# The up projection of the first block as seven block products instead of eight, with the mixed rows kept in DRAM

## The diff under test

Pairs 0 and 1 are multiplied as before. For pairs 2 to 21 the product of a pair is taken as a two-by-two block product. The rows of blocks of the weights are gate and value, their columns the two halves of the inner dimension. The blocks of the activations are the two halves of the inner dimension by the two halves of the tokens. Seven block products (A11, A12, S1 to S3, A22, S4; the form with shared sums) of 4 slices and 3 matmuls replace eight. Sums of weight blocks (S1 to S4) are made by GpSimd for each pair, sums of activation blocks (T1 to T4) once by VectorE. ScalarE rounds seven weight blocks for each pair and copies three partial results out of PSUM (snap), and VectorE adds them back in three joins. Three of the seven low parts are VectorE's, four are GpSimd's. The loops over pairs are written out instead of running as hardware loops. Since the new tiles need room in SBUF, each mixed tile but the last two is stored in DRAM (mid_d, 512 KB each) and all 20 come back in five DMAs, issued by SyncE, and the down projection takes its steps in another order.

```diff
--- before.py
+++ after.py
...
+def up_order(first, last):
+
+    order = []
+    for n in range(first, last):
+        if n == first:
+            order += [(n, "A11"), (n, "A12"), (n, "S2")]
+        else:
+            order += [(n, "S2"), (n, "A12")]
+        order += [(n, "S1"), (n, "S3")]
+        if n + 1 < last:
+            order.append((n + 1, "A11"))
+        order += [(n, "A22"), (n, "S4")]
+    return order
...
+        T1 = alloc(m, ctx, "turned_1", [P, 2, HK, NH], F32R)
         Z = alloc(m, ctx, "z", [P, 2, T])
-        s = up
-        RAW = RAW[:].rearrange("p c (k n) -> p c k n", k=KT)
-        ev = MID[:, 2 * TT:2 * TT + 2].rearrange("p a (b t) -> p (a b) t", b=2)
-        raw_in = [s.raw0, s.raw1]
+        alloc(m, ctx, "mid_staged", [P, 2, T])
+        ST = MID[:, FT - 16:FT - 14]
+        T2, T3 = (alloc(m, ctx, n, [P, 2, HK, NH], F32R) for n in ("turned_2", "turned_3"))
+        HH, HL = (alloc(m, ctx, n, [P, KT, T], F32R) for n in ("h_high", "h_low"))
+        RING = alloc(m, ctx, "up_parts", [P, 7, KT, P], F32R)
+        S = alloc(m, ctx, "weight_sums", [P, 4, NH])
+        SN = alloc(m, ctx, "partial", [P, 2, NH])
+        PARTS = alloc(m, ctx, "first_parts", [P, 2, 2, NH], F32R)
+        SU = alloc(m, ctx, "partial_2", [P, NH])
+        RAWB = alloc(m, ctx, "up_raw_odd", [P, 2, D])
...
+        SLOT = {"A11": 4, "S2": 5, "A12": 6, "S1": 0, "S3": 1, "A22": 2, "S4": 3}
+        part = lambda kind, low: RING[:, SLOT[kind], HK * low:HK * (low + 1)]
...
+        moving = {"A11": B(0, 0), "A12": B(HK, 0), "S2": of(T2), "S1": of(T1), "S3": of(T3), "A22": B(0, 1),
+                  "S4": B(HK, 1)}
+        turned_of = {"T1": of(T1), "T2": of(T2), "T3": of(T3), "T4": B(0, 1)}
+        bank_of = lambda n, kind: 4 * (n % 2) + {"A12": 0, "S1": 1, "S4": 1}.get(kind, 2)
...
+        def times(dve, i):
+            dve.wait_ge(s.silu, i + 1)
+            dve.wait_ge(s.free, 2 * i + 2)
+            if i >= 2:
+                dve.wait_ge(stored[i % 2], 16 * (i // 2))
+            nc.vector.tensor_tensor(ST[:, i % 2], Z[:, 0], Z[:, 1], ALU.mult).then_inc(s.mid, 1)
...
+            def store(i):
+                sp.wait_ge(s.mid, i + 1)
+                sp.dma_start(mid_d[i], ST[:, i % 2]).then_inc(stored[i % 2], 16)
+
+            sp.wait_ge(up.split, 4)
+            load(2)
+            store(0)
+            sp.wait_ge(s.tlo_dve, 3 * HK)
+            load(3)
+            for n in range(FIRST, FT):
+                if n - 1 < FT - 2:
+                    if n > 1:
+                        store(n - 1)
+                if n + 2 < FT:
+                    sp.wait_ge(s.low_dve, dve_at[n, "A22"])
+                    sp.wait_ge(s.low_pool, pool_at[n, "A12"])
+                    sp.wait_ge(s.add, sum_at[n, "S4"])
+                    load(n + 2)
+                if n == FT - 2:
+                    for q, i in enumerate((FT - 2, 0)):
+                        sp.dma_start(first_raw[:, q], t.w_down[i * P:(i + 1) * P, 0:NH]).then_inc(first_loaded[q], 16)
+            for i in range(2):
+                sp.wait_ge(stored[i], 16 * (FT // 2 - 1))
+            for i, (kind, row) in enumerate((("S2", 8), ("S1", 0), ("S3", 12))):
+                products_done(sp, FT - 1, kind)
+                sp.dma_start(MID[:, row:row + HK], mid_d[HK * i:HK * (i + 1)].rearrange("q p t -> p q t")
+                             ).then_inc(mid_in[i], 16)
...
+            def three_sums(n):
+                raw_ready(pool, n)
+                if n > FIRST:
+                    pool.wait_ge(s.low_pool, pool_at[n - 1, "S3"])
+                add(n, 1, source(n, "A21"), source(n, "A22"), ALU.add)
+                pool.wait_ge(s.add, sum_at[n, "S1"])
+                add(n, 2, S[:, 0], source(n, "A11"), ALU.subtract)
+                add(n, 3, source(n, "A11"), source(n, "A21"), ALU.subtract)
+
+            def fourth_sum(n):
+                if n > FIRST:
+                    pool.wait_ge(s.low_dve, dve_at[n - 1, "S4"])
+                pool.wait_ge(s.add, sum_at[n, "S2"])
+                add(n, 4, source(n, "A12"), S[:, 1], ALU.subtract)
...
+            for n in range(FIRST, FT):
+                three_sums(n)
+                if n == FIRST:
+                    fourth_sum(n)
+                low(n, "S2")
+                low(n, "A12")
+                if n > FIRST:
+                    fourth_sum(n)
+                low(n, "S1")
+                low(n, "S3")
...
+            for n, kind in order:
+                low_ready(pe, n, kind)
+                if kind == "A11":
+                    pe.wait_ge(s.free, 2 * (n - 2) + 2)
+                elif kind == "S2":
+                    pe.wait_ge(s.snap, snap_at[n, "1"])
+                    if n == FIRST:
+                        pe.wait_ge(s.tlo_dve, HK)
+                elif kind == "S1" and n == FIRST:
+                    pe.wait_ge(s.tlo_dve, 2 * HK)
+                elif kind == "S3":
+                    pe.wait_ge(s.snap, snap_at[n, "V"])
+                    if n == FIRST:
+                        pe.wait_ge(s.tlo_pool, HK)
+                elif kind == "A22":
+                    pe.wait_ge(s.snap, snap_at[n, "U"])
+                    if n == FIRST:
+                        pe.wait_ge(s.tlo_dve, 3 * HK)
+                elif kind == "S4":
+                    pe.wait_ge(s.joined, join_at[n, "22"])
+                for k in range(HK):
+                    for a, b in ((0, 0), (0, 1), (1, 0)):
+                        last = pe.matmul(PS[:, bank_of(n, kind), :], part(kind, a)[:, k], moving[kind](b, k),
+                                         start=kind in ("A11", "A12", "S1") and k == 0 and a == 0 and b == 0,
+                                         stop=kind in ("A12", "A22", "S4") and k == HK - 1 and a == 1, skip_group_check=True)
+                last.then_inc(s.prod, 1)
...
+            for n in range(FIRST, FT):
+                first_tap(act, n - 1, 0)
+                first_tap(act, n - 1, 1)
+                snap(n, "V")
+                if n + 1 < FT:
+                    cast(n + 1, "A11")
+                silu(act, n - 1)
+                cast(n, "A22")
+                cast(n, "S4")
+                snap(n, "U")
+                if n + 1 < FT:
+                    cast(n + 1, "S2")
+                    cast(n + 1, "A12")
+                    snap(n + 1, "1")
+                    cast(n + 1, "S1")
+                    cast(n + 1, "S3")
...
+            def join(n, which):
+                base = 4 * (n % 2)
+                if which == "11":
+                    products_done(dve, n, "A12")
+                    dve.wait_ge(s.snap, snap_at[n, "1"])
+                    v.tensor_tensor(PS[:, base, :], PS[:, base, :], SN[:, 0], ALU.add).then_inc(s.joined, 1)
+                elif which == "22":
+                    products_done(dve, n, "S1")
+                    dve.wait_ge(s.snap, snap_at[n, "U"])
+                    v.tensor_tensor(PS[:, base + 3, :], PS[:, base + 1, :], SU[:], ALU.add).then_inc(s.joined, 1)
...
+            dve.wait_ge(h.s.free, 2 * KT)
+            for k in range(HK):
+                h.low_done(dve, k)
+                v.tensor_tensor(held["T1"](k), kept(KT + k), kept(k), ALU.subtract).then_inc(s.turned, 1)
+            for k in range(HK):
+                h.low_done(dve, KT + k)
+                h.low_done(dve, KT + HK + k)
+                dve.wait_ge(s.turned, k + 1)
+                v.tensor_tensor(held["T3"](k), kept(KT + HK + k), kept(KT + k), ALU.subtract).then_inc(s.turned, 1)
+            for k in range(HK):
+                dve.wait_ge(s.turned, HK + k + 1)
+                v.tensor_tensor(held["T2"](k), kept(KT + HK + k), held["T1"](k), ALU.subtract).then_inc(s.turned, 1)
+            for k in range(HK):
+                h.low_done(dve, HK + k)
+                dve.wait_ge(s.turned, 2 * HK + k + 1)
+                v.tensor_tensor(held["T4"](k), held["T4"](k), held["T2"](k), ALU.subtract).then_inc(s.turned, 1)
+            turned_low("T2", 0)
+            taps(dve, 0, 0)
+            taps(dve, 0, 1)
+            turned_low("T1", 2)
+            times(dve, 0)
+            low(FIRST, "A11")
+            turned_low("T4", 3)
+            for n in range(FIRST, FT):
+                if n > FIRST:
+                    join_last(dve, n - 1)
+                taps(dve, n - 1, 0)
+                taps(dve, n - 1, 1)
+                join(n, "11")
+                if n + 1 < FT:
+                    low(n + 1, "A11")
+                times(dve, n - 1)
+                low(n, "A22")
+                low(n, "S4")
+                join(n, "22")
...
+DOWN_FIRST = [FT - 2, 0, 1, 2, 3, FT - 1] + list(range(4, FT - 2))
+DOWN_SECOND = [4, 5, 6, 7, FT - 4, FT - 3, FT - 2, FT - 1, 0, 1, 2, 3] + list(range(8, FT - 4))
...
+            sp.dma_start(MID[:, 16:FT], mid_d[12:FT - 4].rearrange("q p t -> p q t")).then_inc(s.mid_in3, 16)
...
+                if i == 6:
+                    sp.wait_ge(late.mid, FT)
```

(216 more changed lines are left out.)

84 lines of the change are left out of this document (51 added, 33 removed).

## The program it belongs to

```python
def channel_mix(h, w_up, ffn_dw_w, ffn_dw_b, w_down):
    z = causal_dwconv(h @ w_up, ffn_dw_w, ffn_dw_b)
    z_gate, z_val = jnp.split(z, 2, axis=-1)
    return (jax.nn.silu(z_gate) * z_val) @ w_down
```

## The kernel as it stood

| what | before |
|---|---|
| time, median of 3 (lowest to highest) | 3128.11 us (3127.43 to 3129.99) |
| the profiled execution: its own time, its span | 3126.41 us, 3124.6 us |
| TensorE (PE) busy | 2990.6 us, 96% |
| VectorE (DVE) busy | 1565.6 us, 50% |
| ScalarE (ACT) busy | 1134.7 us, 36% |
| GpSimd (POOL) busy | 968.4 us, 31% |
| mean granted TensorE clock, share of full | 0.983 |
| DMA, mean over the span | 97 GB/s, 304.42 MB |
| pairs 1 to 21 of the up projection on TensorE | first matmul starts at 753.2 us, the last at 1209.9 us, 2016 matmuls |

### One profiled run, no edit

The page is one execution under the profiler, slowest core; times in us unless marked ns, Lnnn a source line. Parts: engine busy times, 40 slices in busy tenths (PEclk is TensorE's granted clock), DMA queues, the critical chain, the costliest instruction groups (busy, mean ns, idle before and its releaser), DMA issues. The chain is left out here.

```text
span 3124.6 us, 50334 instructions
## 1 busy us (share of the span) xinstructions
PE 2990.6 (96%) x21202; PEld 2374.3 (76%) x21202; DVE 1565.6 (50%) x2328; ACT 1134.7 (36%) x1946; POOL 968.4 (31%) x596
## 2 busy tenths in 40 slices
PE   6999788899999999999999999999999999999998
PEld 4887277787888887887877777777778777777777
DVE  3999855555222233345025434288541344434885
ACT  3011433353222222133134344476322344446753
POOL 3442013113333333332333333242223333331421
PEclk8999899999999999999999999999999999999999
DMA  5111500041111111122213123476531122136754
GB/s 219 48 50 48 207 4 4 21 157 37 51 47 47 47 47 48 51 101 98 68 49 88 48 75 88 142 281 201 182 119 55 41 81 81 48 102 225 266 175 150
DMA packets 282668, 304.42 MB, mean 97 GB/s; under 512 B 11456, under 2 KB 235072, under 8 KB 277984
## 3 DMA queue, kind: packets, MB, share of 16 engines
q1 hardware_dynamic: 215232, 240.53, 23.8%
q10 hardware_dynamic: 67232, 60.96, 6.1%
HBM read 244.69 MB, written 54.66 MB: 96 GB/s over the span
## 5 line engine op out<-in xcount | busy, mean ns | idle before, releaser
L2361 PE MATMUL PS<-x_high_sb,w_high_sb 128*128 128x512 f32 x1296 | 519.3, 401 | 0.0
L2361 PE MATMUL PS<-x_low_sb,w_high_sb 128*128 128x512 f32 x1296 | 506.0, 390 | 0.0
L2361 PE MATMUL PS<-x_high_sb,w_low_sb 128*128 128x512 f32 x1296 | 505.2, 390 | 0.0
L2361 PEld LDWEIGHTS PS<-x_high_sb,w_high_sb 128*128 128x128 f32 x1296 | 243.3, 188 | 71.5 <-issue 23.8
L2361 PEld LDWEIGHTS PS<-x_high_sb,w_low_sb 128*128 128x128 f32 x1296 | 243.3, 188 | 53.1
L2361 PEld LDWEIGHTS PS<-x_low_sb,w_high_sb 128*128 128x128 f32 x1296 | 243.7, 188 | 46.7
L2613 DVE CUSTOM_DVE_ANT_0 scores_sb<-PS,attn_raw_sb,sinks_sb 128x256 f32<-128x256 f32 (+1 forms) x256 | 104.4, 463 | 334.6 <-PE PS L2379 334.6
L1749 DVE SCALAR_TENSOR_TENSOR z_sb<-PS,cols_sb,z_sb 128x1023 f32<-128x1023 f32 x88 | 112.7, 1282 | 313.8 <-ACT z_sb L1735 307.8
L378 PE MATMUL PS<-h_high_sb,up_high_sb 128*128 128x512 f32 x672 | 261.4, 389 | 0.0
L378 PE MATMUL PS<-h_low_sb,up_high_sb 128*128 128x512 f32 x672 | 261.4, 389 | 0.0
L378 PE MATMUL PS<-h_high_sb,up_low_sb 128*128 128x512 f32 x672 | 261.4, 389 | 0.0
(11 more groups left out here) (471 smaller groups left out, 6136.6 us busy)
## 6 DMA issues: line engine op xcount, KB each, us to landing
xbc_sb<-w_in SPq DMA_DIRECT2D x80, 512.0 KB, 3.6
wo_raw_sb<-w_up SPq DMA_DIRECT2D x44, 512.0 KB, 3.7
ada_slots_sb<-ada_w SPq DMA_DIRECT2D x16, 1024.0 KB, 6.8
decays_sb<-running_sums SPq DMA_DIRECT2D x16, 1024.0 KB, 8.5
attn_raw_sb<-state_out ACTq DMA_DIRECT2D x32, 512.0 KB, 3.7
attn_raw_sb<-attn ACTq DMA_DIRECT2D x28, 512.0 KB, 6.4
xbc<-staged_sb ACTq DMA_DIRECT2D x24, 512.0 KB, 3.2
xbc_sb<-xbc SPq DMA_DIRECT2D x16, 768.0 KB, 6.5
```

The lines of the kernel that those rows point to most:

```text
L2361: last = pe.matmul(PS[:, bank, :], a[:, n % 2, k], b[:, k, cols], start=k == 0 and a is WH and b is HH, stop=k == KT - 1 and a is WL)
```

## On the chip

New time over old: 0.9851, so faster.

The kernel after takes 3081.3 us, median of 4 runs (3077.79 to 3090.92), against 3129.05 us for the kernel before, median of 4 runs (3127.43 to 3131.92). The ratio is 0.9851 with a 95% interval of 0.9828 to 0.9875, so the change is worth 39 to 54 us.

A forecast was written before the change was run, and what follows sets the result against it. TensorE was taken to bound the up projection: 3128 us less 54 for dropped matmuls, plus 5 ahead of pair 2 and 6 for late down weights, gave 3085 us, with a range of 3074 to 3102 us.

The forecast's parts named there:

- Twenty pairs drop 240 matmuls, 54 us, all of it on the path: Up projection: seven block products leave 84 of 96 matmuls a pair, at 0.226 us each, saving 54 us.
- VectorE 11 us, GpSimd 10.3, ScalarE about 10 in a pair of 19.0 us, so no stall: Steady up projection: the other engines' estimated work fits into TensorE's 19.0 us a pair, so no stall was expected.
- The queue of VectorE's work and the loads ahead of pair 2 cost 5 us: Ahead of pair 2: activation sums, splits and pair 3's loads queue behind taps of pairs 0 and 1, costing 5 us.
- the cover that I gave every result: Up projection: a handed-over result has at least one block product, 2.7 us, until TensorE needs it.
- The down weights of the third step come some 6 us late behind 9 MB of mixed tiles: Start of down projection: mixed tiles needing nearly 30 us go ahead in the same queue, making these weights 6 us late.
- The hand-overs hold TensorE for 3.4 us in every pair: Up projection rival: snaps, joins and casts cost more than the 2.7 us saved, ending about 3142 us; slower given 0.05.

## Afterwards

### Why the prediction was right

The change made the kernel 47.8 us faster (3129.05 to 3081.3 us) because TensorE, which bounds the up projection, has 240 matmuls fewer and starts one every 0.2267 us there. The number that shows it: with one of the seven products computed twice, so that the 240 matmuls are back and nothing else differs, the kernel took 3132.84 us, and the stretch of pairs 2 to 21 was 52.4 us longer.

- *Twenty pairs drop 240 matmuls, 54 us, all of it on the path.* Right. Pairs 1 to 21 went from 456.7 to 406.0 us, and 50.7 us is the matmuls' 54.4 less 3.7. In the steady stretch TensorE had no wait. The reading behind the step, that 443 matmuls start in 100 us, one every 0.226 us, was slightly off: the window counts two that had started before it, and the 2016 starts before the change lie 0.2267 us apart. It shifts the 54 us by 0.2.
- *VectorE 11 us, GpSimd 10.3, ScalarE about 10 in a pair of 19.0 us, so no stall.* Right in what it concludes, with ScalarE put too high. In 100 us of steady stretch they are busy for 54.6, 50.6 and 44.4 us, which is 10.4, 9.6 and 8.4 us a pair. These groups of after show the half-width operations (shapes, count, busy us, mean ns, idle before):

```profile
L1924 POOL TENSOR_TENSOR up_parts_sb<-weight_sums_sb,up_parts_sb 128x512 fp32r<-128x512 f32 x57 | 73.2, 1298 | 154.6 <-ACT up_parts_sb L2036 154.6
...
L2043 ACT COPY partial_sb<-PS 128x512 f32<-128x512 f32 x59 | 34.5, 585 | 101.5 <-PE PS L2021 101.5
...
L1868 DVE TENSOR_TENSOR PS<-PS,partial_sb 128x512 f32<-128x512 f32 x20 | 14.0, 699 | 124.1 <-PE PS L2021 124.1
```

  Each of these waits long for another, GpSimd for ScalarE's casts and the other two for TensorE, while TensorE waits for none of them: the cover of one block product was enough.
- *The queue of VectorE's work and the loads ahead of pair 2 cost 5 us.* The term was too large. TensorE was idle for 1.7 us in pairs 2 and 3, where VectorE's splits came late (one of them behind the load of pair 3). Another 0.8 us came in pair 21, which I had not seen: in the last pair no product stands between a result that is handed over and the product that needs its bank, so the cover that I gave every result is missing there. Read from start to start, these places cost 3.6 us in all, and the stretch gave back 3.7.
- *The down weights of the third step come some 6 us late behind 9 MB of mixed tiles.* The wait was right in place, cause and size: 5.9 us of idle TensorE. The weights themselves were there 12.3 us after their issue where 2.6 us were usual, nearly 10 us late, and had some 4 us to spare. The 9 MB took 26.9 us (1142.8 to 1169.7 us) where I had nearly 30. What the sum left out is that the clock falls with the wait, which I had named for the kernel before but not priced here. The matmuls that follow run at a granted clock of 0.57 for 4.4 us, and the down projection took 7.9 us more instead of 6. With 5 MB of the mixed tiles loaded later, it took 242.3 us, as before the change; with only two loads of weights in another queue, 243.5 us.
- *The hand-overs hold TensorE for 3.4 us in every pair.* This did not happen; the longest single wait in pairs 2 to 21 was 0.9 us. (The 3142 us of that case also leave out the 5 and 6 us of the two terms above.)

That the sum came out so close is partly luck, as two small errors cancel: 5 + 6 us were expected back and 3.7 + 7.9 us were measured. By the two spans the change is worth 43.9 us, by the medians 47.8; I predicted 43. Parts of the program that the change hardly touches can make such a difference: up to pair 1 an execution took 751 to 756 us, and after the down projection 1662 to 1672 us, in the five traces (the kernels before and after and the three of the experiments). That they make this one is not shown, since each kernel has a trace of one execution only.

### What to carry to other kernels

Where the trace shows TensorE at a steady distance from start to start, work that leaves its stream is worth its count times that distance, not times the duration of one matmul (here 0.2267 and not 0.389 us), as long as the engines that feed it fit into the shorter round and every handed-over result has a product's time of cover. Look at the two ends of such a stretch by themselves. A bulk load that nobody needs soon, issued ahead of a small one that is needed next, delays that one by what is left of its own transfer (here 4 MB, 10 us): put the small one first, or in another queue. An idle gap of TensorE can cost more than its length: after 5.9 us the clock was lower and the loss was 7.9 us, while after waits of under 1 us it stayed full. Read a pace from first and last starts, as a window also counts what was under way at its edge.

### What the runs showed of the hardware

- A second DMA queue shortens the wait of a small load behind a large one, but doesn't free it of the traffic. A load of 256 KB came 12.3 us after its issue behind the last 4 of 9 MB in its own queue, 7.4 us after it in a second queue beside the same traffic, and 2.8 us after it with the traffic moved away. In those 7.4 us the second queue moved 0.46 of 2.96 MB, so it got about a sixth of what the DMA engines moved.
- TensorE's pace did not change when the other engines had much more to do. From 860 to 960 us a window counts 443 matmuls both with VectorE busy for 29.2 us and with 54.6.
- A long gap lowered TensorE's clock, and short ones did not. After 5.9 us without a matmul the granted clock averaged 0.57 for 4.4 us; in 20 us with two waits of 0.9 us and less it was 1.00.
- Writing the hardware loop over pairs out gained nothing: 456.7 us with the loop, 458.4 us without it, at the same count of matmuls and with 1.1 us of waits.
